# Weights of an eight-core decoder block: one casting ring of 22 slots, and all transposes on TensorE

## The chip, the cores and the metric

The kernel runs on the 8 cores of one Trainium2 chip. Each core computes 4096 of the 32768 tokens with all weights; no core needs another. The metric is the device time of the slowest core, in microseconds, as a median of several runs.

## What is computed

One layer with two branches, a causal convolution and gated linear attention (GLA), merged by sigmoid gates. D is 1024, the batch 16, the sequence 2048. Input and weights are fp32.

```python
h = rms_norm(x, norm_g)
c_val, c_gate, c_z, q, k, v, g_lr, g_r, m_conv, m_gla = split(h @ w_in)
# branch A
u = conv31(c_val * sigmoid(c_gate)) + conv_b            # depthwise, causal
y_conv = (silu(layer_norm(u)) * silu(c_z)) @ w_conv_out
# branch B: 4 heads, keys 128, values 256, per-key decay
log_a = log_sigmoid(g_lr @ gate_w2 + gate_b) / 16
o = gla_chunked(q, k, v, log_a)                         # S_t = diag(a_t) S + k v; o = q S
y_gla = (rms_norm(o, gla_norm_g) * silu(g_r)) @ w_gla_out
y = sigmoid(m_conv) * y_conv + sigmoid(m_gla) * y_gla
out = rms_norm(x + y @ w_out, final_g)
```

## The kernel before

A core works through 8 tiles (`t`) of 512 tokens, with bf16 operands. Each engine's program is written out by hand, with semaphores between them, so the order of each queue is the order of the code.

**Units.** The weights are 96 units of 128 x 1024. In a tile TensorE uses them in this order: 0 to 15 gate and value of the GLU (`glu`), 16 to 23 v (`values`), 24 to 31 the conv weights (`conv`), 32 to 39 q and k, 40 to 47 `U_GR`, 48 to 63 `U_CZ` and `U_MC` (`filler`, the gate stage, with the attention between them), 64 to 87 the merge stage (`U_WCO`, `U_MG`, `U_WGO` in turn), 88 to 95 `U_WO`. A unit in position `g = t * 96 + uid` has slot `g % 16` of the ring `wn`; its DMA waits until the last content has been used (`unit_done`) and, if it was stored, until its store has landed (`store_done`).

**Where units come from.** In the first `TE` = 3 tiles a unit is "fresh": GpSimd fetches its fp32 form from `w` with a DMA that casts to bf16 (`fetch`, line 1165). A fresh unit is stored once to `w_b` in bf16 (`store_weights`, line 1349) by SyncE, in the tile that `stored_in` names, and from then on SyncE loads it from `w_b` with a plain DMA (`load_weights`). SyncE has at most `NSTORE` = 8 such stores under way. In tile 0 there are 80 such fetches, in tile 1 56, in tile 2 37. The eight units of `w_gla_out` go another way: SyncE loads fp32 into the staging tile `wf`, and VectorE or ScalarE casts and scales them by `gla_norm_g` (`casts`). The conv units are built on VectorE in tile 0 (`conv_weights`, line 885), into their slots.

**Fetch positions on GpSimd.** `fetch(t, uid)` issues all that is due up to 14 units ahead. It stands in the GLU loop, before and within the loop of the LayerNorm subtraction (line 1276), once behind each part of the attention, and in the merge stage. Line 1276 waits for the statistics of the conv output; VectorE's `ln_scale`, ScalarE's `ln_silu` and the evictions `gate_r` behind it wait for it.

**Conv stage.** TensorE's `conv(t, c)` for c = 0 to 7 uses the PSUM banks 1, 2, 3, 0, 1, 2, 3, 0. SyncE makes its operand with four shift DMAs for each c (`shift`, line 1365). ScalarE evicts to `U1[:, c]` (line 767) and squares (line 776), which frees the bank (`a_cs`).

**Transposes.** x (four groups of 8 in a tile, for the next tile), k (four groups of 4) and the normed o (four groups of 8) are transposed on TensorE into PSUM bank 6 in the early tiles and evicted by ScalarE (`x_evict`, `k_evict`, `o_evict`). From tile 3 on (k and o, `XBAR`) and for tile 4 on (x, `XBAR_X`) they are transposing DMAs that SyncE issues.

## Time and profile before

| | |
|---|---|
| median of 3 runs | 1511.94 us (1510.97 to 1512.93) |
| profiled execution, device time | 1507.56 us |
| its span (slowest core, core 0) | 1506.0 us |
| spans of the eight cores | 1495.5 to 1506.0 us |
| granted TensorE clock, mean by core | 0.990 to 0.994 |
| busy TensorE, VectorE, ScalarE, GpSimd | 96%, 46%, 41%, 30% |
| DMA | 327.88 MB in the span |

The chain of work that ended last lies 82% on TensorE, 7% in DMAs and 3% in issue. The tiles begin, by their first matmul of the GLU stage, at 28.04, 241.60, 432.92, 617.37, 793.24, 969.11, 1145.04 and 1320.91 us.

How to read it: matmuls overlap, so a group's mean duration is longer than the distance of two starts. A wait is put down to what came last; where the profile says "DMA w_b<-sb_wn", a store of weights was awaited, "DMA sb_wn<-w" is a casting fetch, and "sb_wn<-w_b" a plain load. The queue q0 is GpSimd's, q1 SyncE's.

### The profile page before, as it was taken

Reading aid. Unit: us, or ns where it says so; the run is one execution under the profiler, and the core shown is the slowest. Engines: PE = TensorE matmul, PEld = TensorE weight load, DVE = VectorE, ACT = ScalarE, POOL = GpSimd, SP = SyncE. Lnnn points to the kernel's source line nnn. Section 1 sums busy time; section 2 is a strip of 40 time slices with the busy share of each in tenths; the row PEclk is TensorE's granted clock in tenths of the full one; section 3 lists DMA queues with packets and bytes.
Section 4 is the critical chain, followed back from the end, with each engine's and each line's share of the span. In section 5 each row is a group of like instructions: output and inputs, shape, how many; then the busy total and the mean of one; then the engine's idle time right before and its main releaser. Section 6 shows DMA issues by size and latency. Waiting matters only on the chain.

```text
span 1506.0 us, 27903 instructions; the slowest of 8 cores (1495.5 to 1506.0 us)
## 1 busy us (share of the span) xinstructions
PE 1439.4 (96%) x8720; PEld 677.6 (45%) x8720; DVE 695.7 (46%) x1050; ACT 618.8 (41%) x1089; POOL 458.5 (30%) x649
## 2 busy tenths in 40 slices
PE   3988989999899999999999999999999999999997
PEld 1433534445444454444444454444544444444543
DVE  2535535364253653535535454435535355354533
ACT  2434534455234552445333453325424453334521
POOL 5026441254421544104331232203331043212313
PEclk9998999999999999999999999999999999999999
DMA  9996999969989799895968669595786759686571
GB/s 209 270 228 100 219 226 299 232 117 210 235 272 257 184 236 234 284 298 148 254 187 288 194 179 282 153 317 146 218 246 228 240 157 244 190 295 190 153 225 64
DMA packets 223230, 327.88 MB, mean 218 GB/s; under 512 B 67952, under 2 KB 100848, under 8 KB 223088
## 3 DMA queue, kind: packets, MB, share of 16 engines
q1 hardware_dynamic: 198176, 280.73, 61.1%
q0 software_dynamic: 24912, 45.36, 19.2%
q8 instruction: 76, 1.25, 0.3%
q14 instruction: 66, 0.54, 0.1%
HBM read 281.97 MB, written 41.94 MB: 215 GB/s over the span
## 4 chain that ended last, share of the span: by engine, by line
PE 82%; DMA 7%; issue 3%; POOL 2%; SPq 2%; ACT 1%; DVE 1%; POOLq 0%; DVEq 0%; ACTq 0%
PE ps_pb L352 45%; PE ps_pb L401 13%; PE ps_pb L534 7%; PE ps_pb L421 7%; PE ps_pb L515 6%; DMA sb_wn<-w 4%; DMA w_b<-sb_wn 2%; SPq L1365 1%; DMA sb_U<-x 1%; PE ps_pb L477 1%; PE ps_pb L486 1%; PE ps_pb L474 1%; POOL sb_U L1276 1%; POOL sb_wn L1165 1%; SPq L1349 1%
## 5 line engine op out<-in xcount | busy, mean ns | idle before, releaser
L352 PE MATMUL ps_pb<-sb_hT,sb_wn 128*128 128x512 bf16 x3072 | 693.7, 380 | 8.1 <-DMA sb_wn<-w 6.6
L352 PEld LDWEIGHTS ps_pb<-sb_hT,sb_wn 128*128 128x128 bf16 x3072 | 297.3, 98 | 361.7 <-issue 21.2
L401 PE MATMUL ps_pb<-sb_wn,sb_hT 128*128 128x512 bf16 x1024 | 231.6, 385 | 12.4 <-DMA sb_wn<-w 6.1
L1276 POOL TENSOR_TENSOR sb_U<-sb_U,sb_FP 128x512 f32<-128x512 f32 x64 | 91.9, 1455 | 289.3 <-DVE sb_FP L967 288.8
L401 PEld LDWEIGHTS ps_pb<-sb_wn,sb_hT 128*128 128x128 bf16 x1024 | 100.1, 99 | 137.9 <-issue 23.5
L1165 POOL DMA_DIRECT2D sb_wn<-w x173 | 95.8, 563 | 170.6 <-PE ps_pb L401 68.9
L515 PE MATMUL ps_pb<-sb_big,sb_wn 128*128 128x512 bf16 x512 | 122.6, 383 | 9.7 <-DMA sb_wn<-w 9.7
L1238 POOL TENSOR_TENSOR sb_yb<-sb_FP 128x512 bf16<-128x512 f32 x64 | 81.1, 1269 | 156.2 <-DVE sb_FP L1046 156.2
L1224 POOL TENSOR_SCALAR sb_Rbf<-sb_Tst,sb_gar 128x256 bf16<-128x256 f32 x128 | 75.3, 604 | 162.0 <-DVE sb_Tst L1014 161.9
L352 PE MATMUL ps_pb<-sb_big,sb_wn 128*128 128x512 bf16 x512 | 120.0, 383 | 2.3 <-DVE sb_wn L875 2.1
L421 PE MATMUL ps_pb<-sb_big,sb_wn 128*32 128x512 bf16 x2048 | 116.4, 380 | 0.0
L534 PE MATMUL ps_pb<-sb_wn,sb_yb 128*128 128x512 bf16 x512 | 113.0, 379 | 0.0
L821 ACT ACTIVATE sb_FP<-ps_pb 128x512 f32<-128x512 f32 x64 | 38.0, 594 | 156.5 <-PE ps_pb L352 156.5
L743 ACT ACTIVATE sb_FP<-ps_pb 128x512 f32<-128x512 f32 x64 | 38.1, 597 | 140.8 <-PE ps_pb L352 140.7
L895 DVE SCALAR_TENSOR_TENSOR sb_hb<-sb_xa,sb_ssx,sb_Gn 128x1024 bf16<-128x1024 f32 x30 | 38.5, 1285 | 118.9 <-POOL sb_ssx L1211 115.5
L908 DVE SCALAR_TENSOR_TENSOR sb_u<-sb_FP,ps_pb 128x512 bf16<-128x512 f32 x64 | 43.8, 685 | 102.3 <-PE ps_pb L352 91.8
L976 DVE TENSOR_TENSOR sb_U<-sb_U,sb_FP 128x512 f32<-128x512 f32 x64 | 84.0, 1350 | 10.6 <-POOL sb_U L1276 10.6
L1014 DVE SCALAR_TENSOR_TENSOR sb_Tst<-sb_Tst,sb_gar,ps_pb 128x256 f32<-128x256 f32 x128 | 53.0, 477 | 74.5 <-PE ps_pb L486 74.5
L1046 DVE SCALAR_TENSOR_TENSOR sb_FP<-sb_FP,ps_pb 128x512 f32<-128x512 f32 x64 | 43.9, 686 | 84.3 <-PE ps_pb L352 84.2
L515 PEld LDWEIGHTS ps_pb<-sb_big,sb_wn 128*128 128x128 bf16 x512 | 49.6, 98 | 68.2 <-issue 12.0
L421 PEld LDWEIGHTS ps_pb<-sb_big,sb_wn 128*32 128x32 bf16 x2048 | 56.1, 97 | 52.1 <-issue 5.3
L352 PEld LDWEIGHTS ps_pb<-sb_big,sb_wn 128*128 128x128 bf16 x512 | 50.2, 98 | 64.1 <-issue 4.8
(108 smaller groups left out, 1441.0 us busy)
## 6 DMA issues: line engine op xcount, KB each, us to landing
sb_wn<-w_b SPq DMA_DIRECT2D x579, 256.0 KB, 4.2
sb_wn<-w POOLq DMA_DIRECT2D x173, 256.0 KB, 10.6
sb_big<-sb_u SPq DMA_DIRECT2D x256, 135.0 KB, 3.7
w_b<-sb_wn SPq DMA_DIRECT2D x96, 256.0 KB, 8.1
sb_U<-x SPq DMA_DIRECT2D x34, 512.0 KB, 6.2
out<-sb_U SPq DMA_DIRECT2D x32, 512.0 KB, 7.2
sb_xa<-x SPq DMA_DIRECT2D x30, 512.0 KB, 5.2
sb_wf<-w SPq DMA_DIRECT2D x8, 512.0 KB, 8.1
```

The costliest lines, as they stand in the source:

```text
L352: i = e.matmul(pb[b][:], lhsT=wap[:, kc * 128:(kc + 1) * 128], rhs=src[:, kc, :], start=(kc == 0), stop=(kc == 7))
L401: i = e.matmul(pb[b][:], lhsT=hT[:, t % 2, kc, s * 128:(s + 1) * 128], rhs=wap[:, (kc % 2) * 512:(kc % 2) * 512 + 512], start=(kc == 0), s ...
L421: i = e.matmul(pb[b][32 * g:32 * g + 32, :], lhsT=wap[:, g * 256 + j * 32:g * 256 + j * 32 + 32], rhs=u4[:, c, g, 4 * j:4 * j + 512], star ...
L515: i = e.matmul(pb[b][:], lhsT=wap[:, kc * 128:(kc + 1) * 128], rhs=aconv[:, kc, :], start=(kc == 0), stop=(kc == 7))
L534: i = e.matmul(pb[b][:], lhsT=yb[:, kc, s * 128:(s + 1) * 128], rhs=wap[:, (kc % 2) * 512:(kc % 2) * 512 + 512], start=(kc == 0), stop=(kc ...
L976: e.tensor_tensor(out=U1[:, c, :], in0=U1[:, c, :], in1=FP[:, RS, :], op=ALU.mult).then_inc(d_lm, 1)
L1014: e.scalar_tensor_tensor(out=Tst[:, h, :], in0=Tst[:, h, :], scalar=gar[:, h, s:s + 1], in1=pb[2 + h // 2][:, (h % 2) * 256:(h % 2) * 256 ...
L1046: e.scalar_tensor_tensor(out=FP[:, c % 4, :], in0=FP[:, c % 4, :], scalar=1.0, in1=pb[b][:], op0=ALU.add, op1=ALU.mult).then_inc(d_wgo, 1)
L1165: e.dma_start(out=slot(g), in_=w_f[g % N_U]).then_inc(s_wq[W.slot[g]], 16)
L1224: e.tensor_scalar(out=Rbf[:, j % 2, h, :], in0=Tst[:, h, :], scalar1=gar[:, h, s:s + 1], scalar2=1.0, op0=ALU.mult, op1=ALU.mult).then_inc ...
L1238: e.tensor_tensor(out=yb[:, c, :], in0=FP[:, 4 + c % 4, :], in1=FP[:, c % 4, :], op=ALU.add).then_inc(g_yb, 1)
L1276: e.tensor_tensor(out=U1[:, c, :], in0=U1[:, c, :], in1=FP[:, MU, :], op=ALU.subtract).then_inc(g_ln, 1)
```

## The change

- The staging tile `wf` and all `casts` are gone; the units of `w_gla_out` are fresh units like the others, and `gla_norm_g` is applied in `o_evict`, by two activations for one.
- The ring has 22 slots. The conv units of tile 0 are no longer in it: they are built in `U1` (`conv_rows`), TensorE reads them there, and SyncE stores them from there (`store_conv`), after the stores of v. From tile 1 on they are loaded like the others. `W.seq` is the list of units in the ring, `W.at` the position in it.
- Fresh units reach over five tiles: 88, 48, 40, 28 and 12 fetches in tiles 0 to 4, with 40 + 8, 8, 12, 16 and 12 stores.
- GpSimd also fetches behind the LayerNorm loop, and its look-ahead is 20 units for 14.
- In tile 0 ScalarE waits for the stores of the conv units before it evicts to `U1`.
- All transposes are on TensorE, with their evictions on ScalarE, in all tiles; `x_transpose`, `k_transpose`, `o_transpose` on SyncE are gone.

```diff
-XBAR = 3
-XBAR_X = 4
-NB = 16
-NS = 3
-LEAD = 3
+NB = 22
 NSTORE = 8
-TE = 3
+TE = 5
...
 def stored_in(u):
-    return (1, 2, 2)[LATE.index(u) % 3] if u in LATE else 0
+    return (0, 3, 2, 4, 0, 3, 2, 1, 0, 3, 4, 2, 0, 3, 4, 1)[u % 16] if u >= U_Q(0) else 0
...
+        self.built = [g < N_U and is_conv(g) for g in range(n)]
+        self.seq = [g for g in range(n) if not self.built[g]]
+        for i, g in enumerate(self.seq):
+            sl = self.slot[g] = i % NB
...
+    def at(self, t, uid):
+        g = t * N_U + uid
+        return g - min(max(g - U_CONV(0), 0), 8)
...
+        def conv_rows(c):
+            return U1[:, c, :].bitcast(BF16)
...
             def weights(t, uid):
                 g = t * N_U + uid
-                if g in W.stage:
-                    q.wait_ge(*cast_done(g))
-                elif W.built[g]:
+                if W.built[g]:
                     q.wait_ge(d_bc, uid - U_CONV(0) + 1)
+                    return conv_rows(uid - U_CONV(0))
...
             def scores(t, s):
-                if t >= XBAR:
-                    return
                 open_bank(6, a_kt, nth(t, 4, s))
...
             def o_transposes(t, s):
-                if t >= XBAR:
-                    return
...
-                    if more and t + 1 < XBAR_X and 2 <= c < 6:
+                    if more and 2 <= c < 6:
                         x_transposes(t + 1, c - 2)
...
             def o_evict(t, s):
-                if t >= XBAR:
-                    return
                 q.wait_ge(p_ot, nth(t, 4, s))
-                e.activation(out=agla[:, :, s * 128:(s + 1) * 128], in_=pb6[:].rearrange("p (c t) -> p c t", c=8),
-                             func=AF.Copy).then_inc(a_ot, 1)
+                ov = pb6[:].rearrange("p (h k t) -> p h k t", h=4, k=2)
+                av = agla[:, :, s * 128:(s + 1) * 128].rearrange("p (h k) t -> p h k t", k=2)
+                for k in range(2):
+                    i = e.activation(out=av[:, :, k, :], in_=ov[:, :, k, :], func=AF.Copy, scale=pp[:, 24 + k:25 + k])
+                i.then_inc(a_ot, 1)
...
                 for c in range(8):
                     q.wait_ge(p_cm, nth(t, 8, c))
                     if t > 0:
                         q.wait_ge(s_out[c // 2], 16 * t)
+                    else:
+                        q.wait_ge(s_cs[c // 4], 64)
...
             def conv_weights(c):
                 q.wait_ge(c_cst, 16)
-                g = U_CONV(c)
-                q.wait_ge(*unit_done(0, W.prev[g]))
-                if W.stores_before[g] is not None:
-                    q.wait_ge(*store_done(W.stores_before[g]))
-                e.tensor_tensor(out=slot(g).rearrange("p (k m) -> p k m", k=32),
+                e.tensor_tensor(out=conv_rows(c).rearrange("p (k m) -> p k m", k=32),
...
-            fetch(0, 0)
+            fetch(0, 0, NB)
             small_weights()
...
+                for i in range(0, 8, 2):
+                    fetch(t, U_GR(0) + i)
                 for s in range(4):
                     if s < 3:
                         state_bf16(t, s + 1)
...
+            def store_conv(c):
+                q.wait_ge(d_bc, c + 1)
+                e.dma_start(out=w_b[U_CONV(c)], in_=conv_rows(c)).then_inc(s_cs[c // 4], 16)
...
-                for uid in range(U_V(0), U_CZ(0)):
+                for uid in range(U_V(0), U_CONV(0)):
                     load_weights(t, uid)
-                    if uid == U_GR(0):
-                        k_transpose(t)
+                if t == 0:
+                    for c in range(8):
+                        store_conv(c)
+                for uid in range(U_CONV(0), U_CZ(0)):
+                    load_weights(t, uid)
```

## Rows read from the trace of the kernel before

**Rows 1.** the page: its first line, and DMA engines' busy tenths in 40 slices

```profile
span 1506.0 us, 27903 instructions; the slowest of 8 cores (1495.5 to 1506.0 us)
...
DMA  9996999969989799895968669595786759686571
```

**Rows 2.** windows by tile: busy us (count) by engine, then PEclk, DMA share, GB/s

```profile
28.04:241.60 213.56, 193.37 (x1149) 88.53 (x1150) 98.75 (x141) 91.81 (x154) 76.27 (x119) 0.96 0.97 212
241.60:432.92 191.32, 183.21 (x1138) 87.04 (x1136) 87.41 (x130) 82.02 (x143) 73.91 (x114) 0.99 0.92 216
432.92:617.37 184.45, 180.84 (x1137) 86.89 (x1136) 85.62 (x130) 81.80 (x143) 63.34 (x95) 1.00 0.89 236
617.37:793.24 175.87, 175.87 (x1057) 82.51 (x1056) 83.50 (x130) 72.43 (x131) 45.77 (x60) 1.00 0.77 233
```

**Rows 3.** timeline of TensorE in tile 0: start us, us, what, count

```profile
28.04 9.12 PE L352 MATMUL ps_pb<-sb_hT,sb_wn 128*128 128x512 bf16 x32 [1.37 <-ACT sb_hT L651]
...
154.65 0.61 PE L496 MATMUL ps_pb<-sb_identb,sb_big 128*128 128x128 bf16 x8
155.09 3.62 PE L352 MATMUL ps_pb<-sb_hT,sb_wn 128*128 128x512 bf16 x16
```

**Rows 4.** groups by line and form: busy us, mean ns, idle before

```profile
L694 ACT ACTIVATE sb_big<-ps_pb 128x1024 bf16<-128x1024 bf16 x12 | 12.2, 1018 | 0.0
...
L496 PE MATMUL ps_pb<-sb_identb,sb_big 128*128 128x128 bf16 x96 | 7.3, 220 | 0.0
```

**Rows 5.** waits of TensorE in tile 1: us in total, times, longest

```profile
PE ps_pb L515 <- DMA sb_wn<-w: 4.2, 2, 4.0
...
PE ps_pb L401 <- ACT sb_sgr L707: 1.4, 1, 1.4
```

**Rows 6.** waits of TensorE in tile 2

```profile
PE ps_pb L515 <- DMA sb_wn<-w: 2.8, 1, 2.8
```

**Rows 7.** DMA queues in tile 1: packets, MB, share of 16 engines

```profile
q0 software_dynamic: 8064, 14.68, 48.5%
```

**Rows 8.** timeline of GpSimd in tile 0

```profile
77.19 0.53 POOL L1165 DMA_DIRECT2D sb_wn<-w  x1 [12.99 <-DMA w_b<-sb_wn]
...
95.65 0.53 POOL L1165 DMA_DIRECT2D sb_wn<-w  x1 [0.90 <-DMA w_b<-sb_wn]
...
111.47 0.53 POOL L1165 DMA_DIRECT2D sb_wn<-w  x1 [1.58 <-DMA w_b<-sb_wn]
```

**Rows 9.** waits of TensorE in tile 0

```profile
PE ps_pb L401 <- DMA sb_wn<-w: 6.1, 5, 1.8
...
PE ps_pb L401 <- ACT sb_sgr L707: 3.7, 1, 3.7
```

**Rows 10.** timeline of ScalarE in tile 0, its first conv eviction

```profile
78.43 0.69 ACT L767 ACTIVATE sb_U<-ps_pb,sb_pp 128x512 f32<-128x512 f32 x1 [1.26 <-PE ps_pb L421]
```

**Rows 11.** timeline of SyncE in tile 0: issues of weight stores

```profile
8.38 17.72 SPq L1349 DMA_DIRECT2D w_b<-sb_wn  x5
...
77.58 16.50 SPq L1349 DMA_DIRECT2D w_b<-sb_wn  x14
```

**Rows 12.** DMA queues and issues, 28 to 63 us

```profile
q1 hardware_dynamic: 2473, 3.27, 29.4%
...
sb_big<-sb_u SPq DMA_DIRECT2D x16, 135.0 KB, 13.8
w_b<-sb_wn SPq DMA_DIRECT2D x8, 256.0 KB, 13.7
```

**Rows 13.** DMA queues, 85 to 111 us

```profile
q1 hardware_dynamic: 1797, 3.63, 54.7%
```

**Rows 14.** DMA queues, 71 to 77 us

```profile
q1 hardware_dynamic: 1848, 2.28, 104.8%
```

**Rows 15.** timeline of TensorE: ends of the conv stages of tiles 0 and 3

```profile
91.25 1.04 PE L352 MATMUL ps_pb<-sb_hT,sb_wn 128*128 128x512 bf16 x4
...
673.61 0.61 PE L352 MATMUL ps_pb<-sb_hT,sb_wn 128*128 128x512 bf16 x2
```

More of the change, by code:

```diff
@@ L88, in __init__ @@
             last[sl] = g
-            if self.fresh[g] and is_gla(g % N_U):
-                k = len(staged)
-                self.stage[g], self.stage_use[g] = k % NS, k // NS + 1
-                self.engine[g] = "A" if k % 2 else "D"
-                casts[self.engine[g]] += 1
-                self.cast[g] = casts[self.engine[g]]
-                staged.append(g)
-            elif not self.built[g]:
-                way = (sl, self.fresh[g])
-                landed[way] = landed.get(way, 0) + 1
-                self.land[g] = landed[way]
+            way = (sl, self.fresh[g])
+            self.land[g] = landed[way] = landed.get(way, 0) + 1
             if self.keep[g]:
                 stored[sl] = self.store_no[g] = len(self.store_no)
-        self.staged = staged
-        self.stored_at = {g % N_U: g for g in range(n) if self.keep[g]}
+        self.stored_at = {g % N_U: g for g in self.seq if self.keep[g]}
+    def at(self, t, uid):
+        g = t * N_U + uid
+        return g - min(max(g - U_CONV(0), 0), 8)
 class Queue:
@@ L270, in build_nc @@
         s_wq = [sem("wq%d" % i) for i in range(NB)]
-        s_wf = [sem("wf%d" % i) for i in range(NS)]
+        s_cs = [sem("cs%d" % i) for i in range(2)]
         s_ws = [sem("ws%d" % i) for i in range(NSTORE)]
@@ L755, in scalar_program @@
                     for s in range(4):
-                        casts(t, U_V(half) + s)
                         if half == 1 and s % 2 == 1:
@@ L943, in values @@
                         b = value_bank(4 * half + s)
-                        casts(t, U_V(half) + s)
                         if t == 0:
@@ L1154, in fetch @@
             def fetch(t, uid, lead=NB - 2):
-                while fetched[0] < EARLY and fetched[0] < t * N_U + uid + lead:
-                    g = fetched[0]
+                while fetched[0] < W.early and fetched[0] < W.at(t, uid) + lead:
+                    g = W.seq[fetched[0]]
                     fetched[0] += 1
-                    if not W.fresh[g] or g in W.stage:
+                    if not W.fresh[g]:
                         continue
```

175 lines of the change are left out of this document (22 added, 153 removed).

## The prediction

> **What bounds the kernel now.** I read the page first. Of the 1506.0 us TensorE is busy for nearly all, as its row shows; the row of the DMA engines has two dips, near 113 to 150 us and near 301 to 339 us [rows 1]. Then I cut the span at the tiles. TensorE works without a gap through tile 3: 175.87 us busy in 175.87 us [rows 2]. Tiles 4 to 6 read the same to within 0.06 us, and the last tile has the same work with the tail of the kernel behind it. These five tiles are bound by TensorE alone, so anything added to its instructions there lengthens the kernel by its full cost, and anything taken off the DMA engines there gives nothing. The first three tiles are longer: 213.56, 191.32 and 184.45 us. They differ from the others in two things: TensorE does the transposes that later tiles leave to DMAs, and fp32 weights come in by casting DMAs. All that the change can win lies in these three tiles, and it is what is left of their excess when the transposes are taken off.
>
> **Term 1: transposes put back on TensorE.** Take distances between starts, not durations, since matmuls overlap. Eight transposes of o start at 154.65 us and the next matmul at 155.09: 0.44 us [rows 3]. Four of k are the same instructions at half the count, 0.22 us, and eight of x cost what eight of o do. A tile has four groups of each: 0.88 + 1.76 + 1.76 = 4.4 us. Tiles 3 to 6 get all of it (the x transposes of a tile are for the next one), tile 7 gets k and o alone: 4 x 4.4 + 2.64 = 20.2 us. All of it lies on the path. Cross-check: a tile without stalls would take 175.87 + 4.4 = 180.3 us, and tile 2 has 180.84 us of busy TensorE [rows 2].
>
> The evictions come with them. Twelve per tile on ScalarE, the largest 1.02 us [rows 4]; the o eviction becomes two halves. That is about 12 us of ScalarE per tile, which has 72.43 of 175.87 us in use. Tiles 0 to 2 run exactly this schedule of transposes and evictions on one PSUM bank, and I found no wait of the TensorE for such an eviction after the start-up; I price it at nothing, at most 1 us in all. SyncE loses its waits for the transposes; in tiles 3 to 7 nobody waits for SyncE, so that is worth nothing.
>
> A page sees term 1 otherwise. The Trainium skill, "TensorE: Matmul & The Clock Gate", section "Part 4: PE-mode transpose", gives about 275 ns for one transpose in a kernel and says that transposes do not count as busy for the clock. By that figure 368 transposes would be about 100 us, as an estimate. The trace has a mean duration of 220 ns, near it, but starts that are 55 ns apart [rows 3, 4], and a granted clock of 1.00 in tile 2 with its 80 transposes [rows 2].
>
> **Term 2: stalls of tiles 1 and 2.** Tile 1 is 191.32 - 180.3 = 11.0 us over a stall-free tile, tile 2 4.15 us. TensorE waits there for a casting DMA ahead of line 515, the first weights of the merge stage (4.2 us and 2.8 us), and for a ScalarE eviction that hangs on GpSimd (1.4 us) [rows 5, 6]. The cause of the first is the second dip of the DMA engines: GpSimd issues no fetch in the gate stage, so the engines run dry and the merge stage starts with a short ring. The change fetches there, has 22 slots for 16, and has 48 fp32 units in tile 1 instead of 56 and 12 + 8 stores over tiles 1 and 2 instead of 19 + 37. A casting unit costs 1.66 us of all 16 engines (48.5% of 191.3 us over 56 units [rows 7]). Later tiles get more fp32 units (40, 28, 12 in tiles 2 to 4 instead of 37, 0, 0). Against a load of half that price the worst addition is 28 x 0.9 = 25 us in tile 3, whose DMA share is 0.77 with the transposes still in it [rows 2]: it fits. I take back all of the excess but the waits for ScalarE and its kin, 1.9 and 0.5 us: gains of 9.1 and 3.6 us. As bounds: 5 and 2, or the full 11.0 and 4.15. New small waits in tiles 3 and 4, of the kind of tile 2, cost 0.5 us (0 to 3).
>
> **Term 3: tile 0, the large one.** At first sight this tile gains most. GpSimd stands before its fetches until the store of the slot's last content has landed (13.0 us at 77.19), and comes to its part of the LayerNorm only after the fetch of 111.47 us [rows 8]. TensorE pays with 6.1 us of waits for DMAs at line 401 and 3.7 us for ScalarE behind that GpSimd work [rows 9]. With 22 slots, and the 8 conv units out of the ring, these waits shrink.
>
> But the change adds a wait. The conv weights are now built in `U1`, and the eviction of conv group c writes the same `U1[:, c]`. So ScalarE waits in tile 0, ahead of its eviction at line 767, until four conv stores have landed (`s_cs`), again for the second four. Queued behind it on ScalarE are all later evictions; behind those TensorE, because conv group 4 needs the bank of group 0. Today this eviction is at 78.43 us [rows 10], just behind the matmuls. So when do these stores land?
>
> The trace of before tells it, through the slots. Unit 40 needs the slot of the first conv unit, unit 47 that of the last, and these two fetches are released at 95.65 and 111.47 us [rows 8]. So the eight conv stores land from some 95 to 111 us today. They can't be sooner by issue: SyncE is at the stores from 77.58 us and needs 16.50 us for 14 [rows 11]. After the change they stand one place later in the same queue, since one more unit is stored ahead, and they meet more competition: today GpSimd is held back by just these stores, while with 22 slots it may run to unit 44 of the ring. The queue of the stores gets 29.4% of the engines from 28 to 63 us, when casting fetches are dense, and 54.7% from 85 to 111 us; alone it moves 2.28 MB in 6 us [rows 12 to 14]. At 63 us 16 of the 32 shift DMAs and 5 + 8 of the 33 stores up to the last conv store have been issued [rows 11, 12], and at 13.7 us from issue to landing some four of these stores are still on their way. So 16 shifts (0.14 MB each) and 24 stores (0.26 MB each) are left. The first part of them, the shifts and 9 stores, is 4.6 MB, 12 us for the engines at the rate of the queue alone, and at a share between the two, 40%, some 30 us. The second, 7 stores and the 8 conv stores, is 3.9 MB, 10 to 11 us, and at 54.7% 20 us. 63 + 30 + 20 = 113, taken as 114 us, with the first four near 108. Bounds: 100 us if the fetches are not denser than today and the deeper queue helps; 122 us if the fetches of all 22 further units (36 us) and the 23 us of the hardware queue must all be through first.
>
> From there: evictions of groups 0 to 3 start at 108, group 4 of conv starts at 109.4, its eviction at 114, and the conv stage ends near 117 us instead of 91.25 [rows 15]. From the end of the conv stage a tile needs what tile 3 needs (793.24 - 673.61 = 119.6 us [rows 2, 15]) and 4.4 us of transposes: 124.0 us. After 25 us of idle TensorE the clock has to rise again: the first 32 matmuls of the kernel took 9.12 us [rows 3], where 16 later matmuls have 3.62 us with the overlap at their end, so 2 us. Tile 0 ends at 117 + 124 + 2 = 243 us instead of 241.6: 1.5 us **later**, though every other stall in it is gone, because while TensorE stands the fetches catch up. Bounds: conv end at 104 (230 us, 11.6 earlier) and at 125 (251 us, 9.4 later). The 11 us of dry DMA engines in the gate stage are worth nothing of their own then. The eight more fetches that GpSimd issues before it casts its small constants delay nothing, as TensorE is then in its first 9 us of matmuls.
>
> The skill bears on this: "DMA: Bandwidth & Descriptors", in its anatomy of a DMA, says that each engine takes turns between its queues, packet by packet. By that rule the larger packets of casting units win over the smaller ones of the stores whenever both queues are full; the shares of 28 to 63 us agree. It speaks for the late end of the bounds.
>
> **Sum.** +20.2 (transposes) + 1.5 (tile 0) - 9.1 - 3.6 + 0.5 + 0.5 (evictions) = +10.0 us. The profiled execution took 1507.6 us, so its like would be 1517.6; against the median of 1511.9 it is **1522 us**.
>
> **Rivals.**
> A, faster: the conv stores are hidden. If they land before about 85 us, tile 0 loses only its old stalls: conv end 89.5, tile end 89.5 + 124 = 213.5, and with some DMA waits left 219, so -22.6 in place of +1.5: 1498 us. For it: the ring takes less waiting in the queues. Against: today's landing, 95 to 111. It decides from a conv end of about 107 us (last store landed at 104): earlier than that, and the kernel is faster than before.
> B, no change: the stores land at 100 to 105, tile 0 gains 6 to 11 us, sum within 3 us: 1512 us.
> C, worse: late stores (122 us) and fp32 units that stall tiles 1 to 4 as today: +20.2 + 9.4 - 7 + 3 = +26, 1537 us at the end, 1530 more likely.
> D, the change's transposes cost by their duration: 368 x 0.22 us (the mean of one [rows 4], if each waited for the last) = 81 us in place of 20: 1583 us. The page named above says nearly that; the trace of tiles 0 to 2 contradicts it.
>
> **How the numbers follow.** About 0.2% (3 us) is what can be told from no change. Forecast (1515 to 1529): 0.62; C: 0.10; D: 0.02; B: 0.10; A and smaller gains: 0.16. So slower 0.74, same 0.10, faster 0.16. The range runs from 1507 (conv end at 104 and full gains in tiles 1 and 2) to 1531.
>
> **What would show it.** Right: tiles 3 to 6 at 180.3 us each and no gap of TensorE in them; waits of ScalarE at its conv eviction for a store from U1, 25 to 35 us in tile 0; TensorE idle from about 83 to 109 us; tile 1 near 182. Wrong: a conv stage of tile 0 that ends before 107 us, tiles 3 and 4 with waits for casting DMAs of over 3 us, or transposes more than 70 ns apart.

## The result, and the profile after

| | before | after |
|---|---|---|
| median | 1512.43 us (in the same series) | 1544.4 us (1543.28 to 1548.44) |
| ratio, 95% interval | | 1.0218 [1.0198, 1.0238] |
| profiled execution, its span | 1507.6, 1506.0 us | 1544.7, 1543.1 us |

The kernel became slower by 32 us, not by 10: the sign was as forecast, and so was the wait that costs most; the size was three times as large and outside the range. Executions in which part of the chip's cores ran at a much lower granted clock are left out of the medians and ratios. The profiled execution of the kernel before took 1507.6 us, less than its median of 1512.4, so the two spans differ by 37 us and not by 32.

The page after, its head and the row of the DMA engines, to lay beside [rows 1]:

```profile
span 1543.1 us, 28694 instructions; the slowest of 8 cores (1530.6 to 1543.1 us)
...
DMA  9995799987989779896789768694666846586451
```

Windows by tile, after (busy us and count by engine, then PEclk, DMA share, GB/s), to lay beside [rows 2]:

```profile
27.13:268.53 241.40, 189.76 (x1149) 89.30 (x1150) 90.88 (x133) 87.14 (x150) 79.98 (x131) 0.89 0.91 196
268.53:450.44 181.91, 180.62 (x1138) 87.10 (x1136) 86.50 (x130) 83.42 (x147) 69.97 (x106) 1.00 0.89 210
450.44:631.83 181.39, 180.66 (x1138) 86.91 (x1136) 85.70 (x130) 83.04 (x147) 65.36 (x98) 1.00 0.87 217
631.83:814.68 182.85, 180.91 (x1137) 86.96 (x1136) 86.25 (x130) 82.85 (x147) 59.05 (x88) 1.00 0.81 220
814.68:995.46 180.78, 180.52 (x1138) 87.03 (x1136) 84.03 (x130) 82.83 (x147) 50.44 (x70) 1.00 0.76 217
995.46:1175.77 180.31, 180.31 (x1137) 87.10 (x1136) 83.77 (x130) 83.13 (x147) 44.90 (x58) 1.00 0.63 200
```

Differences to before, tile by tile: start -0.9, tile 0 +27.8, tile 1 -9.4, tile 2 -3.1, tile 3 +7.0, tiles 4 to 6 +4.9, +4.4, +4.4, tile 7 +1.9: +37.1 us of span. The predicted terms for tiles 1 and 2 were -9.1 and -3.6, for tiles 3 to 7 +20.2 and some +1 of small waits (measured +22.6). Nearly all of the miss is in tile 0: +27.8 instead of +1.5.

In tile 0 TensorE has one long wait, for the evictions of the first conv groups; its other waits there are 7 us in sum. The waits of TensorE over the whole span (us in total, times, longest):

```profile
PE ps_pb L398 <- ACT sb_sgr L708: 46.0, 1, 46.0
...
PE ps_pb L365 <- ACT sb_sgr L643: 4.5, 5, 1.6
PE ps_pb L491 <- DMA sb_wn<-w: 3.1, 2, 2.5
```

The timelines of ScalarE, TensorE and SyncE around it (start us, us, what, count, in brackets the idle time before and its releaser):

```profile
122.46 0.69 ACT L699 ACTIVATE sb_U<-ps_pb,sb_pp 128x512 f32<-128x512 f32 x1 [47.99 <-DMA w_b<-sb_U]
```

```profile
73.70 5.36 PE L385 MATMUL ps_pb<-sb_big,sb_U 128*32 128x512 bf16 x96
125.08 0.62 PE L398 MATMUL ps_pb<-sb_sgr,sb_onesb 128*32 128x512 bf16 x4 [46.02 <-ACT sb_sgr L708]
125.46 6.36 PE L385 MATMUL ps_pb<-sb_big,sb_U 128*32 128x512 bf16 x64
...
137.42 1.90 PE L316 MATMUL ps_pb<-sb_hT,sb_wn 128*128 128x512 bf16 x8
```

```profile
55.22 8.32 SPq L1241 DMA_DIRECT2D sb_big<-sb_u  x4
...
67.22 8.82 SPq L1241 DMA_DIRECT2D sb_big<-sb_u  x4
...
91.55 8.36 SPq L1221 DMA_DIRECT2D w_b<-sb_wn  x7
100.02 6.40 SPq L1225 DMA_DIRECT2D w_b<-sb_U  x8
```

Read from the bottom: SyncE reaches the conv stores at 100.02 us only, since at 55 and 67 us it needs over 8 us to hand over four shift DMAs. The stores land at 110.6 to 122.4 (first four) and 117.9 to 126.3 us. ScalarE stands for 48 us until the fourth has landed, TensorE for 46. The first conv eviction is at 122.46 instead of 78.43 [rows 10], and the conv stage ends at 137.42 us instead of 91.25 [rows 15].

The prediction named competition by GpSimd's fetches as what delays the stores; the runs a3 and a4 below test it. Queues from 28 to 63 us, after (packets, MB, share of 16 engines), beside [rows 12]:

```profile
q0 software_dynamic: 2489, 4.53, 80.4%
q1 hardware_dynamic: 2183, 2.96, 27.1%
```

The Trainium skill, "DMA: Bandwidth & Descriptors", section "Queues, rings and completion order", has each engine take turns between its queues packet by packet. The trace agrees: 2489 and 2183 packets, nearly equal numbers, though the shares are three to one. From 63 to 91 us SyncE's queue moved 7.34 MB in the kernel before and 4.61 MB after. Its row there, before, then after:

```profile
q1 hardware_dynamic: 5534, 7.34, 81.6%
```

```profile
q1 hardware_dynamic: 3772, 4.61, 49.9%
```

The place was taken by fetches: by 90 us 33 casting fetches have landed where the kernel before has 26, by 105 us 39 against 31. Eight units at 1.66 us [rows 7] are, as an estimate, 13 us of all engines ahead of the conv stores. The fourth landed 14.4 us after the forecast's 108; that the two numbers are near each other proves nothing by itself, since the forecast had counted some competition already.

### The profile page after: what moved, and what is told of

Read it like the earlier page. It is cut to its first block, busy times and chain, and to the rows that moved or that the text cites. A ratio compares the mean times of both kernels' runs of the same rounds, so it can differ in the third digit from the quotient of the medians.

```text
span 1543.1 us, 28694 instructions; the slowest of 8 cores (1530.6 to 1543.1 us)
## 1 busy us (share of the span) xinstructions
PE 1454.2 (94%) x9088; PEld 699.2 (45%) x9088; DVE 691.2 (45%) x1042; ACT 665.7 (43%) x1169; POOL 479.5 (31%) x692
## 4 chain that ended last, share of the span: by engine, by line
PE 85%; DMA 4%; SPq 3%; issue 2%; POOL 2%; DVE 2%; ACT 1%; POOLq 0%; DVEq 0%; ACTq 0%
PE ps_pb L316 46%; PE ps_pb L365 11%; PE ps_pb L385 7%; PE ps_pb L491 7%; PE ps_pb L472 6%; SPq L1241 2%; DMA sb_wn<-w 1%; DMA w_b<-sb_U 1%; SPq L1221 1%; DVE sb_U L874 1%; PE ps_pb L436 1%; PE ps_pb L445 1%; PE ps_pb L439 1%; PE ps_pb L453 1%; PE ps_pb L330 1%
## 5 line engine op out<-in xcount | busy, mean ns | idle before, releaser
L365 PE MATMUL ps_pb<-sb_wn,sb_hT 128*128 128x512 bf16 x1024 | 226.0, 379 | 5.6 <-ACT sb_sgr L643 4.5
L1047 POOL DMA_DIRECT2D sb_wn<-w x216 | 120.0, 567 | 305.5 <-PE ps_pb L316 89.3
L1158 POOL TENSOR_TENSOR sb_U<-sb_U,sb_FP 128x512 f32<-128x512 f32 x64 | 88.6, 1405 | 178.2 <-DVE sb_FP L865 177.8
L472 PE MATMUL ps_pb<-sb_big,sb_wn 128*128 128x512 bf16 x512 | 121.0, 379 | 0.0
L316 PE MATMUL ps_pb<-sb_big,sb_wn 128*128 128x512 bf16 x512 | 118.3, 379 | 0.0
L385 PE MATMUL ps_pb<-sb_big,sb_wn 128*32 128x512 bf16 x1792 | 102.0, 379 | 0.3 <-issue 0.3
L857 DVE CAST sb_sgr<-sb_U 128x512 bf16<-128x512 f32 x64 | 27.4, 429 | 154.7 <-ACT sb_U L699 154.7
L699 ACT ACTIVATE sb_U<-ps_pb,sb_pp 128x512 f32<-128x512 f32 x64 | 44.0, 688 | 93.3 <-DMA w_b<-sb_U 48.0
L491 PEld LDWEIGHTS ps_pb<-sb_wn,sb_yb 128*128 128x128 bf16 x512 | 49.8, 98 | 66.0 <-issue 8.5
```

What stands on the lines that cost most here:

```text
L316: i = e.matmul(pb[b][:], lhsT=wap[:, kc * 128:(kc + 1) * 128], rhs=src[:, kc, :], start=(kc == 0), stop=(kc == 7))
L365: i = e.matmul(pb[b][:], lhsT=hT[:, t % 2, kc, s * 128:(s + 1) * 128], rhs=wap[:, (kc % 2) * 512:(kc % 2) * 512 + 512], start=(kc == 0), s ...
L385: i = e.matmul(pb[b][32 * g:32 * g + 32, :], lhsT=wap[:, g * 256 + j * 32:g * 256 + j * 32 + 32], rhs=u4[:, c, g, 4 * j:4 * j + 512], star ...
L472: i = e.matmul(pb[b][:], lhsT=wap[:, kc * 128:(kc + 1) * 128], rhs=aconv[:, kc, :], start=(kc == 0), stop=(kc == 7))
L491: i = e.matmul(pb[b][:], lhsT=yb[:, kc, s * 128:(s + 1) * 128], rhs=wap[:, (kc % 2) * 512:(kc % 2) * 512 + 512], start=(kc == 0), stop=(kc ...
L699: e.activation(out=U1[:, c, :], in_=pb[b][:], func=AF.Identity, scale=0.5, bias=pp[:, c:c + 1]).then_inc(a_cu, 1)
```

## The experiments

The "gap" is TensorE's wait ahead of its first sums over a conv eviction. Tile 1 "begins" with its first matmul, on the slowest core; "casts" are the casting fetches landed by 240 us; tile 0 has 88, and in e2 some of the 95 are for tile 1.

| kernel | gap | conv stores landed | casts | tile 1 begins | time, us | ratio to before |
|---|---|---|---|---|---|---|
| before | | | | 241.6 | 1512.4 | |
| changed | 46.0 | 110.6 to 126.3 | 78 | 268.5 | 1544.4 | 1.0218 [1.0198, 1.0238] |
| a3 | 29.7 | 102.6 to 110.0 | 85 | 252.6 | 1528.5 | 1.0106 [1.0089, 1.0123] |
| a4 | 15.5 | 89.4 to 94.6 | 88 | 246.3 | 1522.8 | 1.0069 [1.005, 1.0088] |
| c2 | 9.1 | 83.9 to 89.2 | 88 | 244.7 | 1520.7 | 1.0064 [1.0048, 1.008] |
| a1 | none | | 86 | 248.5 | 1522.7, 1524.3 | |
| b1 | none | | 88 | 247.1 | 1533.3 | 1.0117 [1.0094, 1.014] |
| d1 | 6.1 | 82.7 to 90.7 | 88 | 229.2 | 1514.8 | 1.0019 [1.0006, 1.0032] |
| e2 | 3.5 | 76.8 to 82.9 | 95 | 225.7 | 1516.5 | 1.003 [1.0016, 1.0045] |

### Where the loss is: the gap and the transposes

**a1_rows_elsewhere.** The conv weights are built in `xa` and `yb`, which are free at that time, so that no eviction has to wait for their stores.

```diff
 def conv_rows(c):
-    return U1[:, c, :].bitcast(BF16)
+    if c < 4:
+        return xa[:, c // 2, (c % 2) * 512:(c % 2) * 512 + 512].bitcast(BF16)
+    return yb[:, 2 * c - 8:2 * c - 6, :].rearrange("p a t -> p (a t)")
...
-        else:
-            q.wait_ge(s_cs[c // 4], 64)
...
```

> The changed kernel, with the conv weights built in the first half of xa and in yb in place of U1. The eight stores stay where they are in SyncE's queue, but ScalarE no longer waits for them before its conv evictions; the x load of tile 1 and the first eviction of the gate stage into yb wait for them, 50 us later. Theory (ScalarE's wait for the stores costs tile 0 the 46.0 us gap): the gap is gone, a few waits for casting fetches come in its place, tile 0 falls from 241.4 to 195-205 us, median 1544 -> 1500-1508. Rival (the DMA engines limit tile 0, and any order has to move the same bytes before the merge stage): the gap comes back as waits for weights in the q, k and merge stages, tile 0 stays above 225 us, median above 1528.

Its times are 1522.65 and 1524.32 us. The gap is gone and the time 21 us below the changed kernel's, so the wait that the change added is the main cause. But the theory's 1500 to 1508 missed as well: with the conv stage ending at 108.4 us tile 1 should begin at 108.4 + 124 + 2 = 234, and it begins at 248.5. TensorE now waits elsewhere in tile 0 (one core, whole span):

```profile
PE ps_pb L387 <- DMA sb_big<-sb_u: 12.4, 5, 4.5
PE ps_pb L367 <- ACT sb_sgr L647: 12.4, 5, 9.5
...
PE ps_pb L493 <- DMA sb_wn<-w: 3.6, 3, 2.0
```

The first of these waits lies within the conv stage. Behind it come the longest of the second row, 9.5 us, and the 3.6 us of the third: 13 of the 14.5 us. The 9.5 us hang on GpSimd, whose part of the LayerNorm stood behind a fetch that waited for a weight store to land (timeline of GpSimd in a1):

```profile
135.73 0.62 POOL L1049 DMA_DIRECT2D sb_wn<-w  x1 [9.21 <-DMA w_b<-sb_wn]
```

**a2_transposes_only.** The kernel before, with nothing but its transposes changed.

```diff
-XBAR = 3
-XBAR_X = 4
+XBAR = 8
+XBAR_X = 8
```

> The kernel before, with the constants XBAR and XBAR_X at 8, so that all transposes are on TensorE and nothing else changes. Theory (55 ns a transpose, all on the path, evictions hidden): tiles 3 to 6 at 180.3 us each for 175.87, the last one 2.6 us longer, the median 20 us over the kernel before: 1532. Rival (hidden evictions do not stay hidden, PSUM bank 6 is shared by three kinds of transposes): over 1536, with waits of TensorE for ScalarE. Rival (the freed DMA engines give something back): under 1528.

1533.27 us (1532.26 to 1534.38), ratio 1.0138 [1.012, 1.0155]: +21 us. Two of its tiles:

```profile
802.87:983.18 180.31, 180.31 (x1138) 87.12 (x1136) 83.72 (x130) 82.33 (x143) 44.93 (x58) 1.00 0.64 200
983.18:1163.52 180.34, 180.34 (x1138) 87.11 (x1136) 83.80 (x130) 82.33 (x143) 44.94 (x58) 1.00 0.63 200
```

Term 1 of the prediction holds to a microsecond: 80 transposes lengthen a tile by 4.4 us, at a granted clock of 1.00. The price of the Trainium skill ("TensorE: Matmul & The Clock Gate", "Part 4: PE-mode transpose"), about 275 ns each, would make 100 us of 368, as an estimate; the run shows 21.

**a3_stores_first.** SyncE issues the conv stores ahead of the last stores of v.

```diff
+                if t == 0:
+                    shift(t, 7)
+                    for c in range(8):
+                        store_conv(c)
                 load_weights(t, U_V(0))
-                shift(t, 7)
+                if t > 0:
+                    shift(t, 7)
...
-                    for c in range(8):
-                        store_conv(c)
```

> The changed kernel, with the eight conv stores put ahead of the last eight stores of v (and the last shift DMA ahead of them) in SyncE's queue in tile 0. Theory (the conv stores stand last in a queue that moves slowly against casting fetches): they are issued near 92 instead of 100 us and land by 105-115 instead of 110-126, the gap of TensorE shrinks from 46 us by 8-12, median 1532-1537. Rival (only the bytes ahead on all queues count, the casting fetches take the place): gap within 3 us of 46, median 1541-1547.

The gap fell by 16 us, more than expected, and the time with it, to 1528.5 us. When the fourth conv store landed, 39 casting fetches had landed in a3 and 43 in the changed kernel: the seven stores that stood ahead cost their own time and that of the fetches that got in beside them.

**a4_fetches_held.** The order of SyncE as in the change; GpSimd's lead in the first loop is kept at 14 units and less, and it goes on only when the conv stores have landed.

```diff
-            fetch(0, 0, NB)
+            fetch(0, 0, 14)
...
-                    fetch(t, U_CV(c))
+                    fetch(t, U_CV(c), NB - 2 if t > 0 else min(14, 24 - 2 * c))
+                if t == 0:
+                    q.wait_ge(s_cs[1], 64)
```

> The changed kernel with GpSimd's fetches of tile 0 held to 14 ahead in the GLU stage, and none beyond the first unit of q until the last conv store has landed. Theory (10 casting fetches more than before are served ahead of the stores, 1.66 us each): the conv stores land 15 us earlier, by 107-112 us, the gap shrinks to 28-32 us, and q weights that then land late cost 2-8 us: median 1530-1538. Rival (the depth of the ring has nothing to do with it; the place of the stores in SyncE's queue alone decides): gap 43-46 us and the late q weights on top, median 1546-1555.

The gap is 15.5 us and the time 1522.75, better than both expected. The stores themselves took far less. Issues of these eight stores, first the changed kernel (KB each, median us from issue to landing), then a4:

```profile
w_b<-sb_U SPq DMA_DIRECT2D x8, 256.0 KB, 17.0
```

```profile
w_b<-sb_U SPq DMA_DIRECT2D x8, 256.0 KB, 3.5
```

So GpSimd's fetches decide when the conv stores land, and they do it through the queue of SyncE too: in the changed kernel the stores are issued from 100 us on, with 12 of SyncE's transfers and one casting fetch in flight, in a4 from 86 us on, with 5 of SyncE's and no fetch. Holding the fetches back costs nothing that can be seen: a4 has landed 88 units by 240 us and the changed kernel 78. There GpSimd had issued all 45 fetches that its look-ahead allows by 111 us, and then stood for the LayerNorm statistics, which hang on the gap (timeline of GpSimd, changed kernel):

```profile
143.75 0.53 POOL L1047 DMA_DIRECT2D sb_wn<-w  x1 [32.24 <-DVE sb_FP L865]
```

From 120 to 150 us the changed kernel's DMA engines ran at a share of 0.35 and a4's at 1.06:

```profile
120.00:150.00 30.00, 24.92 (x233) 11.32 (x234) 11.23 (x18) 13.14 (x20) 6.12 (x8) 0.82 0.35 90
```

```profile
120.00:150.00 30.00, 28.42 (x156) 14.40 (x155) 17.83 (x24) 17.46 (x38) 17.35 (x26) 1.00 1.06 177
```

### The change's other two parts

**b3_no_gate_fetch.** The changed kernel without its fetches behind the LayerNorm loop.

```diff
-                for i in range(0, 8, 2):
-                    fetch(t, U_GR(0) + i)
```

> The changed kernel without the four fetch positions behind GpSimd's LayerNorm loop. Theory (the fetches in the gate stage fill the dip of the DMA engines and take the waits ahead of the merge stage from tiles 1 and 2): waits for casting fetches of 3-5 us each come back in tiles 0 to 2, median 5-12 us over the changed kernel, 1549-1556. Rival (22 slots carry the merge stage over anyway, with the fetches between the parts of the attention): within 3 us of 1544.

1554.57 us (1551.89 to 1557.11), ratio 1.0259 [1.0236, 1.0283], where the changed kernel has 1.0218. The time lies in the theory's range, but what the theory said did not happen: no wait for a casting fetch is in tiles 1 and 2 of the profiled core. Core 6, at full clock, has the same two tiles in b3 as in the changed kernel (b3 first):

```profile
254.27:436.07 181.80, 179.42 (x1119) 86.98 (x1136) 86.48 (x130) 83.28 (x147) 70.04 (x106) 1.00 0.88 214
436.07:616.97 180.90, 179.42 (x1119) 86.99 (x1136) 85.59 (x130) 82.98 (x147) 65.45 (x98) 1.00 0.86 217
```

```profile
262.58:444.38 181.80, 180.49 (x1138) 87.04 (x1137) 86.52 (x130) 83.33 (x147) 70.07 (x106) 1.00 0.88 212
444.38:625.28 180.90, 180.47 (x1137) 86.97 (x1136) 85.60 (x130) 82.99 (x147) 65.40 (x98) 1.00 0.87 217
```

The longer time is that of the other die: its cores have a granted clock of 0.969 to 0.975 and spans of 1550.7 to 1555.5 us, cores 4 to 7 have 0.980 to 0.985 and 1528.5 to 1545.5 us, where the changed kernel has 1530.6 to 1539.8. That the fetches in the gate stage earn anything is not shown; the rival, that 22 slots carry the merge stage anyway, fits the traces of tiles 1 and 2.

**b4_ring16.** `NB = 22` back to `NB = 16`.

> The changed kernel with 16 slots in the ring for 22 (look-ahead 14 for 20). Theory (the deep ring is what lets casting fetches ahead of the conv stores in tile 0, and fills the merge stages of tiles 1 to 4): the gap of TensorE before the conv sums shrinks from 46 us to 28-38 us, while tiles 1 to 3 lose 3-10 us to waits for weights: median 1530-1545. Rival (depth plays no part in the gap): 44-48 us, median 1546-1556.

1570.59 us (1565.05 to 1573.95), ratio 1.0376 [1.0342, 1.041]: both expectations missed, on the far side. The gap is indeed shorter (31.0 us), but the stages behind it pay, and tiles 1 to 4, which are those with fp32 units, take 183 to 190 us on the eight cores instead of 181 to 185. The wait that is new (TensorE in b4, whole span):

```profile
PE ps_pb L398 <- ACT sb_sgr L708: 31.0, 1, 31.0
PE ps_pb L472 <- DMA sb_wn<-w: 16.5, 5, 4.4
```

With a casting ring that lasts five tiles the larger ring is worth some 20 us: 24 by the two ratios, 18 by the median spans of cores 4 to 7 (1553.3 and 1534.9 us), whose granted clock is nearer to that of the changed kernel.

### What binds tile 0 when the gap is gone

**b1_elsewhere_held.** a1 and a hold like that of a4 (until the shift DMAs have landed) together.

```diff
+                if t == 0:
+                    q.wait_ge(s_u4[7], 64)
```

> The conv weights in xa and yb, and besides GpSimd held in the GLU stage of tile 0 to 14 units ahead and to the first unit of q until the last shift DMA has landed. Theory (SyncE's DMAs of tile 0 are late because casting fetches that nobody needs yet share the engines with them; the fetches catch up later without loss): the waits for shift DMAs (12.4 us with the conv weights elsewhere alone) and for ScalarE behind GpSimd (9.5 us) fall below 8 us in sum, tile 0 takes 203-212 us for 219.6, median 1506-1514. Rival (all in all the engines are the limit of tile 0): the waits only move to the q units and the merge stage, tile 0 at or above 217 us, median 1520 or more.

1533.30 us; the cores of one die had a granted clock of 0.981 to 0.986, those of the other 0.992 and more and spans of 1512 to 1523 us. Most of these too miss the expected 1506 to 1514. The waits for shift DMAs and for ScalarE are gone as expected, but tile 1 begins at 247.1 us: as the rival has it, the waits moved to the weights, 21 us in tile 0:

```profile
PE ps_pb L318 <- DMA sb_wn<-w: 8.3, 10, 1.6
PE ps_pb L367 <- DMA sb_wn<-w: 6.1, 4, 2.3
PE ps_pb L493 <- DMA sb_wn<-w: 6.1, 4, 2.6
```

That left the question on which the later runs were spent: four kernels with gaps of 0 to 15.5 us begin tile 1 within 244.7 and 248.5.

**c2_stores_first_and_held.** a3 and a4 together, without a new line.

> The changed kernel with both remedies at once: the stores of the conv weights ahead of the last stores of v (as in a3_stores_first), and GpSimd's fetches of tile 0 held back until they have landed (as in a4_fetches_held). Both theories expect the gap of TensorE ahead of the conv eviction to fall below 8 us (15.5 with the hold alone). Theory: what is left of the gap costs nothing any more, since tile 0 is then bound by the bytes: the kernel without any gap (b1_elsewhere_held) ended its tile 0 at 247 us too, with the DMA engines full from 90 us on. So tile 0 ends at 244 to 248 us here as well, and the time is 1519 to 1525, that of the hold alone. Rival: each microsecond of the gap is paid for in full; then tile 0 ends near 237 and the time is 1508 to 1515.

1520.72 us (1519.73 to 1521.96): the gap fell by 6.4 us and the time by 2, as the theory of the bytes has it. The window of its tile 0:

```profile
27.00:244.69 217.69, 192.72 (x1149) 88.15 (x1150) 91.07 (x133) 87.73 (x151) 80.78 (x131) 0.95 1.02 218
```

217.69 us at a share of 1.02 are 222 us of DMA work; the changed kernel's 241.40 at 0.91 are 220, the same work with 22 us of idle engines between. The kernel before has 213.56 at 0.97: 207. The product is rough, as the share reaches 1.08 in dense stretches and the work then exceeds the time; the bytes say the same. Tile 0 moves 45.2 MB in the kernel before, 47.2 in the changed one and 47.4 in c2, whose 218 GB/s is the highest rate of the three. The conv stage ends at 100.6 us in c2, 37 us sooner than in the changed kernel, and tile 1 begins only 24 us sooner.

**c4_short_lead.** a4, with the ring used as 16 slots in tile 0, so that less is moved ahead for tile 1.

```diff
 def fetch(t, uid, lead=NB - 2):
+    if t == 0:
+        lead = min(lead, 14)
...
-    while loaded[0] < W.n and loaded[0] < at + NB:
+    while loaded[0] < W.n and loaded[0] < at + (16 if t == 0 else NB):
```

> The kernel of a4_fetches_held with the 22 slots used as 16 within tile 0: in all of tile 0 GpSimd fetches at most 14 units ahead and SyncE loads at most 16 ahead, so that tile 0 moves some 6 units fewer for tile 1. Theory (tile 0 is bound by the bytes that it moves, about 1.66 us of all DMA engines for a casting unit): the first matmul of tile 1 is 3 to 8 us earlier than the 246.3 of the hold alone, and tile 1 is longer by as much or more, since these units then come in tile 1: time 1522 to 1530. Rival (tile 0 is bound by its chain of stages): tile 1 begins at 246 as before, and only tile 1 grows: 1525 to 1533.

1524.42 us, ratio 1.009 [1.0072, 1.0109]; tile 1 begins at 246.9. The time lies in both ranges, but the start of tile 1 goes against the theory as I had put it. The expectation was badly thought out: fetches are issued in the order of use, so those for tile 1 stand behind the last of tile 0 and can't delay it. Only what is moved between the fetches of tile 0 can, and that is the stores.

**d1_fewer_stores_tile0.** c2 with 12 of 40 ring stores moved out of tile 0.

```diff
-    return (0, 3, 2, 4, 0, 3, 2, 1, 0, 3, 4, 2, 0, 3, 4, 1)[u % 16] if u >= U_Q(0) else 0
+    return (0, 3, 2, 4, 1, 3, 2, 1, 2, 3, 4, 2, 4, 3, 4, 1)[u % 16] if u >= U_Q(0) else 0
```

> The kernel of c2_stores_first_and_held with 12 of the 40 ring stores of tile 0 moved to tiles 1 to 4 (28, 12, 16, 16, 16 stores in place of 40, 8, 12, 16, 12); these units are fetched as fp32 for longer (60, 48, 32, 16 casting fetches in tiles 1 to 4 in place of 48, 40, 28, 12). Theory (tile 0 is bound by the bytes it moves, and a store is some 0.8 us of all DMA engines): tile 1 begins 6 to 9 us sooner than the 244.9 of c2, at 236 to 239; tile 1, with 12 more fetches at 0.85 us over a plain load, still fits (DMA share 0.96) and loses 0 to 3 us: time 1512 to 1518. Rival (tile 0 is bound by its fetches in their order, 88 at 1.66 us and the work behind the last, and stores between them do not matter): tile 1 begins at 243 to 246 and the time is 1519 to 1525.

1514.78 us, ratio 1.0019 [1.0006, 1.0032], where c2 had 1.0064. Tiles 0 and 1 of d1:

```profile
27.00:229.17 202.17, 188.84 (x1157) 89.25 (x1158) 90.59 (x133) 89.03 (x152) 83.85 (x138) 0.98 1.04 218
229.17:420.75 191.58, 182.86 (x1138) 87.52 (x1137) 86.68 (x130) 83.38 (x147) 76.17 (x118) 0.98 0.89 201
```

Twelve stores fewer, 15.5 us less in tile 0. It moves 44.1 MB, 3.3 less than in c2, and at the same 218 GB/s that is 15 us: tile 0 of c2 is bound by its bytes. Tile 1 gives 9.7 us of it back on this core, with 60 casting fetches for 48; on the other seven cores it takes 181.9 to 184.3 us, within the 0 to 3 us expected.

**e2_more_moved_tensor.** Eight more stores moved (odd units of the GLU, to tiles 3 and 4).

```diff
-    ... if u >= U_Q(0) else 0
+    ... if u >= U_Q(0) else (3 + u // 2 % 2 if u < 16 and u % 2 else 0)
```

> d1_fewer_stores_tile0 with the same eight stores moved as well: 20, 12, 16, 20, 20 ring stores and 88, 68, 56, 40, 20 casting fetches in tiles 0 to 4; all transposes on TensorE. Theory: tile 1 starts 3 to 7 us sooner than in d1, but its 68 casting fetches bring its DMA share to 1.0 and give 3 to 8 us back: time 1511 to 1518. Rival: the fetches of tile 1 still fit and the gain is kept: 1507 to 1511.

1516.46 us, ratio 1.003 [1.0016, 1.0045]. Tile 1 begins 3.4 us earlier still. Tile 0 moves 41.8 MB, 2.2 less than in d1, which would be 10 us: the bytes alone no longer bind it. Tile 1 keeps its 182 us at a DMA share of 0.97; tiles 2 and 3 pay on the slowest core:

```profile
225.73:407.59 181.86, 180.46 (x1137) 86.98 (x1136) 86.51 (x130) 83.17 (x147) 80.15 (x126) 1.00 0.97 208
407.59:596.65 189.06, 182.34 (x1137) 87.36 (x1136) 86.24 (x130) 82.90 (x147) 74.12 (x114) 0.99 0.94 216
596.65:788.22 191.57, 183.49 (x1137) 87.38 (x1136) 86.08 (x130) 82.84 (x147) 63.38 (x96) 0.98 0.85 221
```

By their intervals d1, with 28 stores in tile 0, and e2, with 20, can't be told apart.

### A version with the transposing DMAs

**b2_dma_transposes.** b1 with `XBAR = 3`, `XBAR_X = 4`; for lack of semaphores a ring of 19; VectorE scales the units of `w_gla_out` in their slots in tile 0, where they are stored.

```diff
+XBAR = 3
+XBAR_X = 4
-NB = 22
+NB = 19
...
+    if is_gla(u):
+        return 0
```

> The same, with the transposes of k and o from tile 3 on and of x from tile 4 on by SyncE's transposing DMAs, as in the kernel before; the units of w_gla_out are scaled in place on VectorE in tile 0, stored once, and the ring has 19 slots. Theory (the transposes on TensorE cost 20.2 us and buy nothing): 18-22 us below the held version, 1486-1494, under both kernels. Rival (the transposes left the DMAs to make room for the fp32 units of tiles 3 and 4): waits for weights in tiles 3 and 4, less than 14 us gained.

1531.28 us, ratio 1.0101 [1.0072, 1.0129]: a miss. Tiles 6 and 7 are as short as before, but up to tile 5 TensorE waits for transposes (600 to 1200 us, slowest core):

```profile
PE ps_pb L345 <- DMA sb_big<-sb_big: 6.8, 2, 3.6
PE ps_pb L345 <- DVE sb_FP L983: 4.2, 1, 4.2
```

**c1_dma_transposes_late** has `XBAR = 5` and `XBAR_X = 5`, **c3_dma_transposes_tile4** `XBAR = 4` and `XBAR_X = 5`.

> The kernel of b2_dma_transposes with one number changed: the transposing DMAs begin with tile 5 (x of tile 5, made in tile 4, included) in place of tile 3. TensorE does the transposes of tiles 0 to 4. In b2 tiles 3, 4 and 5 took about 8, 12 and 6 us more than tiles 4 and later of the kernel before, with TensorE waiting for the transposed o and for work of VectorE and ScalarE behind k and o; from tile 6 on nothing. Theory: in those tiles the transposing DMAs stand in SyncE's queue behind loads, stores and waits for casting fetches, which go on to tile 4. With tile 5 as the start they meet none: tiles 3 and 4 take 183 and 181 us, tiles 5 to 7 175.9, 175.9 and 237.7 (counted to the end), together 953 us in place of 966 of the changed kernel. With the first three tiles as in b2 (546 us) the span is about 1505 us and the time 1505 to 1514. Rival: the ring of 19 slots is what costs time in tiles 3 to 5 of b2; then they take 185 us and more here too, and the time is 1518 to 1530.

> As c1_dma_transposes_late, but k and o are transposed by DMAs from tile 4 on (x from tile 5 as there). Tile 4 still has casting fetches and stores. Theory (transposing DMAs queued with them come late): tile 4 takes 181 to 190 us, no less than with TensorE's transposes (181), and the time is that of c1 or up to 8 us more. Rival: tile 4 takes 178, since it is rid of 48 of its transposes at 55 ns each, and the time is 2 to 3 us below c1.

In c1 tiles 3 and 4 take 182 to 184 and 181 to 183 us, as expected, and from the start of tile 3 to the end it takes 898 to 901 us, where b2 took 903 to 914: the waits of b2 came from transposing DMAs that ran beside casting fetches, not from the ring of 19. Its one execution with all cores at a granted clock of 0.991 or more took 1511.97 us; in four others pairs of cores lay at 0.973 to 0.975 and the times were 1529 to 1534. c3 has the same pattern (1526 to 1535), and its cores at 0.989 and more have spans of 1497.8 to 1512.8 us, c1's 1497.8 to 1510.4: no difference can be told between the two.

**d2_c2_with_dma_transposes** puts c1's transposes on c2, **d3_both** adds the moved stores of d1.

> c2_stores_first_and_held (conv rows in U1 again, stores first, fetches held) with the transposing DMAs from tile 5 on, a ring of 19 and the units of w_gla_out scaled in place, as in c1. Theory: c1 gave 1512.0 us where no pair of cores had a lower granted clock, with tiles 6 and 7 at 175.9; the same tiles here, and tile 0 as in c2: 1508 to 1514. If it is the placement of the conv rows that makes pairs of cores fall to a granted clock of 0.974 in most executions of c1, all executions of this one lie there; if it is the transposing DMAs or the ring of 19, most are near 1530.

> d2 with 11 fewer stores in tile 0, as in d1 (36, 10, 13, 14, 15 ring stores in tiles 0 to 4 in place of 47, 6, 9, 14, 12). Theory: the gain of d1 (6 to 9 us in tile 0, 0 to 3 us given back) on top of d2: 1501 to 1508, below the kernel before. Rival: nothing from the stores, 1508 to 1514 as d2.

d2 took 1508.68 and 1511.49 us in two executions and 1530 to 1535 in nine others, with pairs of cores at 0.962 to 0.974: its median of all, 1532.2, is that of the lower clock. d3 took 1510.28 us (1508.14 to 1513.01), ratio 0.9991 [0.998, 1.0001], and no pair fell. It is level with the kernel before, 34 us below the changed one.

**e1_more_moved** is d3 with the eight stores of e2 moved too.

> d3_both with eight more stores (odd units of the GLU) moved from tile 0 to tiles 3 and 4: 28, 10, 13, 18, 19 ring stores and 88, 60, 50, 37, 19 casting fetches in tiles 0 to 4. Theory (bytes bind tile 0, and the other tiles have room): tile 1 begins 3 to 7 us before the 236.0 of d3, tiles 1 to 4, whose DMA shares of 0.80 to 0.91 rise by 0.04, give back 0 to 3 us: time 1503 to 1509, below the kernel before. Rival (d3 is already at the chain of stages in tile 0, and the bytes only move the waits to tile 1): 1509 to 1514.

1510.40 us, ratio 0.9992 [0.9978, 1.0006]: no further gain, as in e2. No version was found that is measurably faster than the kernel before.

## Why the prediction was wrong, point by point

- **Term 1, transposes: right.** +20.2 forecast, +21 by a2, at 180.31 us per tile in place of 180.3.
- **Term 2, tiles 1 and 2: the sizes right, the cause in part not borne out.** -9.1 and -3.6 forecast, -9.4 and -3.1 measured. The prediction put it down first to the dip in the gate stage, which the new fetches there fill; b3, without these fetches, has the same tiles 1 and 2. By b4 the ring carries it: with 16 slots these tiles take 183 to 189 us. What the smaller number of fp32 units in tile 1 gives was not tested. That the size came out is in part luck.
- **Small waits, evictions: right.** Tile 3 has 2.5 us over 180.3, tile 4 0.5; forecast 0.5, bound 3.
- **Term 3, tile 0: the step that failed is the landing of the conv stores** (first four near 108, last 114; bounds 100 and 122). Measured: 122.4 and 126.3. The shares that the forecast took for SyncE's queue, 40% and then 54.7%, were not too high: from 63 to 91 us it had 49.9%, from 91 to 127 us 56.9% (row below). The term that was mis-sized is the work of that queue behind 63 us, 8.5 MB at the 0.38 MB per us that [rows 14] give, 22.5 us of full share. Measured were 4.61 + 6.12 = 10.7 MB and 0.499 x 28 + 0.569 x 36 = 34.5 us of full share, 0.31 MB per us. A little of that is for stores issued behind the conv stores. I had taken the rate of the best 6 us, and counted too little of what was issued and had not landed at 63 us: I took four stores, and the trace of before has six stores and 8 of the 16 shift DMAs still on their way (8 of 16 in the changed kernel too). 12 us of work at a share of 54% are 22 us, in part made up by the higher share.

```profile
q1 hardware_dynamic: 3746, 6.12, 56.9%
```

- **The step from the landing to the end of the conv stage** took 9 us (108 to 117) and needed 15 (122.46 to 137.42). TensorE stops behind its first three conv groups, since the sums over groups 0 and 1 wait for their evictions, and not behind the fourth with the bank; so a fourth group comes behind the gap too. And the clock costs: at a granted clock of 0.76 in the 12 us behind the gap 64 matmuls took 6.36 us, where 96 took 5.36 ahead of it (their end overlapping).
- **"While TensorE stands the fetches catch up" is wrong.** They do until GpSimd's look-ahead of 20 units is used up, at 111 us; then the DMA engines idle (share 0.35 from 120 to 150 us). I treated tile 0 as a chain of stages with 124 + 2 us behind the conv stage; the changed kernel needed 131, with 4.7 us of waits for fetches and an eviction in them. So its tile 0 ended late by 14.4 us for the landing, 6 for the end of the conv stage and 5 behind it, some 25 us in all. What a shorter gap can win back is another matter: as c2 and d1 show, tile 0 then meets its DMA work, 207 to 222 us [rows 2 has its share of 0.97].
- **Rival A is refuted with its own condition nearly met.** In c2 the conv stores land at 84 to 89 us, and tile 1 begins at 244.7 us, not at 213 to 219. Its break-even, a conv stage ended at 107 us, is refuted too: a4 ended it at 106.2 and c2 at 100.6 us, and both are slower than the kernel before. The DMA share in [rows 2] spoke against it, and I read it only for tiles 1 to 3.

The parts together: 22 to 24 us of the loss are what shortening the gap gave back (changed kernel less a4 or c2), 20 the transposes, and some 12 were earned in tiles 1 and 2.

## What to carry to other kernels

A tile or stage with a DMA share near 1 is priced by adding up the bytes of its transfers at the rate that its dense stretches show, before any chain of waits is followed: here a gap of zero gave no more than a gap of 15 us, and twelve stores fewer gave 15 us. Before a buffer is shared with a store that something on the path waits for, ask what a deeper prefetch puts in front of that store: the same change that removes GpSimd's waits delays SyncE's landings. A time inside the expected range does not confirm the cause: look for the waits that the cause foresees (tiles 1 and 2 of b3 had none of them). A share read from a stretch in which the prefetcher was held back is no measure for one in which it is not. A rate for a mixed queue is taken over a long stretch, not from its best microseconds.
